# Six feed-forward blocks on one core: the order of VectorE's weight remainders and of its gating product

**Profile.** One profiled execution on the slowest core, in us unless ns is written; L12 is line 12 of the kernel. 1 busy time (PEld: TensorE's weight loads), 2 busy tenths in 40 slices (PEclk: granted clock), 3 DMA queues, 4 the chain that ended last, 5 costly groups with the idle time before them and its releaser, 6 DMA issues.

```text
span 2422.2 us, 49209 instructions
## 1 busy us (share of the span) xinstructions
PE 2369.4 (98%) x18954; PEld 2194.9 (91%) x18954; DVE 1753.7 (72%) x2918; ACT 1188.9 (49%) x1864; POOL 75.2 (3%) x149
## 2 busy tenths in 40 slices
PE   8999999999999999999999999999999999999998
PEld 6877877778998999998999998999889999988998
DVE  5788799988866875786766778665567657777665
ACT  5454522223555444556544556544556445566444
POOL 1000000000000000000400000000000000000000
PEclk9999999999999999999999999999999999999999
DMA  8433355555433555322455532455425554313553
GB/s 320 157 107 124 109 191 182 184 187 170 161 122 126 196 182 175 131 97 97 166 185 185 174 133 97 170 182 184 160 83 180 190 177 151 126 63 117 202 178 129
DMA packets 119716, 378.32 MB, mean 156 GB/s; under 512 B 11655, under 2 KB 29063, under 8 KB 119184
## 3 DMA queue, kind: packets, MB, share of 16 engines
q1 hardware_dynamic: 107040, 328.62, 39.6%
q0 software_dynamic: 12528, 47.62, 5.6%
HBM read 375.15 MB, written 1.05 MB: 155 GB/s over the span
## 4 chain that ended last, share of the span: by engine, by line
PE 78%; DVE 11%; issue 6%; ACT 3%; DMA 1%; DVEq 1%; SPq 0%; ACTq 0%
PE gb L633 20%; PE gb L635 20%; PE gb L634 20%; DVE w_lo L602 2%; DVE W L1711 1%; PE mb L635 1%; PE mb L633 1%; PE mb L634 1%; ACT w_hi L594 1%; DMA X<-in_x 1%; DVE W L1323 1%; DVE W L1324 1%; PE mb L1122 1%; PE mb L747 1%; PE gb L719 1%
## 5 line engine op out<-in xcount | busy, mean ns | idle before, releaser
L633 PE MATMUL gb<-Xs,w_hi 128*128 128x256 f32 (+1 forms) x3390 | 1027.2, 303 | 9.4 <-DVE w_lo L602 4.8
L635 PE MATMUL gb<-Xs,w_lo 128*128 128x256 f32 (+1 forms) x3390 | 1014.4, 299 | 0.0
L634 PE MATMUL gb<-Xs,w_hi 128*128 128x256 f32 (+1 forms) x3304 | 984.1, 298 | 0.0
L594 ACT ACTIVATE w_hi<-raw 128x1024 fp32r<-128x1024 f32 x578 | 606.9, 1057 | 668.6 <-PE gb L635 635.5
L602 DVE TENSOR_TENSOR w_lo<-raw,w_hi 128x1024 fp32r<-128x1024 f32 x578 | 701.3, 1223 | 201.0 <-ACT w_hi L594 192.8
L633 PEld LDWEIGHTS gb<-Xs,w_hi 128*128 128x128 f32 x3390 | 639.9, 189 | 58.2 <-issue 18.4
L635 PEld LDWEIGHTS gb<-Xs,w_lo 128*128 128x128 f32 x3390 | 639.6, 189 | 26.1
L634 PEld LDWEIGHTS gb<-Xs,w_hi 128*128 128x128 f32 x3304 | 623.9, 189 | 22.4 <-issue 1.0
L634 PE MATMUL gb<-Fs,w_hi 128*128 128x256 f32 (+1 forms) x966 | 277.9, 288 | 0.0
L633 PE MATMUL gb<-Fs,w_hi 128*128 128x256 f32 (+1 forms) x880 | 248.3, 282 | 0.7 <-ACT Pj L1860 0.7
L635 PE MATMUL gb<-Fs,w_lo 128*128 128x256 f32 (+1 forms) x880 | 247.4, 281 | 0.0
(11 more groups left out here) (486 smaller groups left out, 3255.1 us busy)
## 6 DMA issues: line engine op xcount, KB each, us to landing
raw<-in_up SPq DMA_DIRECT2D x260, 512.0 KB, 3.5
raw<-in_down SPq DMA_DIRECT2D x96, 512.0 KB, 3.6
R<-in_mod_later POOLq DMA_DIRECT2D x80, 512.0 KB, 3.8
raw<-in_gdn_in SPq DMA_DIRECT2D x64, 512.0 KB, 3.5
raw<-in_down SPq DMA_DIRECT2D x48, 384.0 KB, 3.9
raw<-in_hgrn_in SPq DMA_DIRECT2D x32, 512.0 KB, 4.3
raw<-in_ev_in SPq DMA_DIRECT2D x24, 512.0 KB, 4.2
raw<-in_gla_in SPq DMA_DIRECT2D x24, 512.0 KB, 4.0
```

The lines of the kernel that those rows point to most:

```text
L594: nc.scalar.activation(hi, raw[:, slot, 0:hi.shape[1]] if len(hi.shape) == 3 else like(raw[:, slot], hi), ACT.Identity).then_inc(*hi_ready ...
L633: nc.tensor.matmul(to, weight_block(w_slot, 0, k), x_hi, start=start, stop=False)
L634: nc.tensor.matmul(to, weight_block(w_slot, 0, k), x_lo, start=False, stop=False)
L635: return nc.tensor.matmul(to, weight_block(w_slot, 1, k), x_hi, start=False, stop=stop)
```

**Starting point.**

| what | value |
|---|---|
| time, median of 3 runs | 2419.97 us (2417.55 to 2424.59) |
| the profiled execution: its own time, its span | 2423.85 us, 2422.2 us |
| busy over the span: TensorE matmul, weight load, VectorE, ScalarE | 98%, 91%, 72%, 49% |
| layer 0, 293 to 535 us: TensorE busy, matmuls; VectorE busy | 241.17 of 242.00 us, 1031; 219.45 us |
| layer 1, 775 to 900 us: TensorE busy, matmuls; VectorE busy | 124.11 of 125.00 us, 1063; 107.06 us |
| TensorE's waits in 293 to 540 us, in 775 to 905 us | 0.8 us for a remainder (L602); 1.1 us for L1338 |
| gating product L1336 in the last four blocks (88) | idle before it 36.0 us in 75 cases, until TensorE |
| granted clock of TensorE in the two stretches | 1.00 |

**Reference program.**

```python
def conv_ffn(h, w_up, conv_w, conv_b, w_down):      # layers 0 and 1 of the first part
    a, b = jnp.split(h @ w_up, 2, axis=-1)
    a = dwconv3(a, conv_w) + conv_b                  # 3 taps along the tokens
    return (jax.nn.silu(a) * b) @ w_down

def swiglu(x, w_in, w_down):                         # four layers of the second part
    gate, up = jnp.split(x @ w_in, 2, axis=-1)
    return (jax.nn.silu(gate) * up) @ w_down
```

**Change tried.** In `pair(i)` of `dve_ffn`, which all six blocks use, the second remainder of each pair is made behind the instructions that take the pair out of the banks, no longer ahead of them. Nothing else differs.

```diff
@@ -1325,8 +1325,6 @@
                                                                  in1=t3[:, :, 1:T], op0=ALU.mult, op1=ALU.add))
                         nc.vector.scalar_tensor_tensor(out=t3[:, :, 0:T - 1], in0=a3[:, :, 1:T], scalar=tap[2],
                                                        in1=t3[:, :, 0:T - 1], op0=ALU.mult, op1=ALU.add).then_inc(*conv_done.inc())
-                    if not peeled or late:
-                        dve_tile(dve)
                     dve.wait_ge(*gemm_out.due("dve"))
                     dve.wait_ge(*silu_done.due("dve"))
                     gemm_taken.due("dve", 2)
@@ -1338,6 +1336,8 @@
                         nc.vector.tensor_tensor(hid[:, 1, jj, :], g, hid[:, 0, jj, :], ALU.subtract).then_inc(*gemm_taken.inc(1 if late else 2))
                     else:
                         nc.vector.tensor_tensor(Pj[:, jj, 0:n], g, bb, ALU.mult).then_inc(*gemm_taken.inc(2))
+                    if not peeled or late:
+                        dve_tile(dve)
                     if mods is not None and not isinstance(i, int):
                         for v in (2 * u, 2 * u + 1):
                             dve_mod_tile(dve, i * 4 + (MOD_TILES + mods + v), v)
```

**Outcome.** The edit cost 1.1% of the run time.

| | before | with the change |
|---|---|---|
| time, median of 4 runs each | 2422.28 us (2417.55 to 2425.22) | 2450.14 us (2447.85 to 2453.03) |
| ratio | 1 | 1.0114, 95% interval 1.0100 to 1.0128 |
| span of the profiled execution | 2422.2 us | 2451.3 us |
| VectorE busy | 1753.7 us, 72% | 1747.0 us, 71% |
| VectorE idle before the product, until ScalarE's SiLU, layers 0 and 1 | none | 17.7 us and 10.7 us |

The kernel became 1.1% slower, by 27.9 us. VectorE's instructions are the same in number (2918) and in length (1873 and 1872 us when they are added up; the busy time counts an overlap once); they stand idle in a new place. The two traces hold the same 18954 matmuls in the same order, so the n-th of one can be set against the n-th of the other. The table gives the start after the change less the start before; it is worked out from the two traces.

A forecast was written before the change was run, and what follows sets the result against it. TensorE hardly waits in the up projections, VectorE is almost as full; the SiLU wait lifts VectorE's round above TensorE's. 2420 + 13 (layer 0) + 5.5 (layer 1) = 2438.5 us; predicted 2438, 8 in 10 between 2428 and 2445.

The forecast's parts named there:

- The main cause: Layers 0 and 1: moving the 1.22 us remainder leaves VectorE idle for ScalarE's SiLU, some 0.78 and 0.57 us a pair.
- the lead of the ready weights: Layers 0 and 1: ready weights, at most a few us ahead, swallow about 3 and 1.5 us of the loss.
- the predicted 7 us without the lead: Layer 1: VectorE's round becomes 5.93 us, 0.33 over TensorE's 5.60; 7 us for 21 pairs.
- The gap of layer 0: Layer 0: 0.78 us idle per pair makes VectorE's round 12.03 us, 0.8 over TensorE's 11.23; 16 us for 20 pairs.
- The four later blocks: Later feed-forwards without convolution: VectorE has idle time, remainder still ready two tiles ahead; nothing, or 1 us for first pairs.
- The way to the other side: Banks come free about 0.6 us earlier per pair, remainders' lead absorbs stalls, time stays 2419 us; within 0.3%: chance 0.12.

**Why the prediction was right in kind and too low.**

**The main cause, which was forecast.** The kernel became slower because VectorE now stands idle for ScalarE's SiLU in each of the 44 pairs of layers 0 and 1, 17.7 and 10.7 us in all, where one remainder of a weight tile (1.22 us) used to fill that time. The remainder is the low part of a weight tile, which TensorE needs before it can begin the tile. VectorE's round for a pair of tiles grew from 11.25 to 12.15 us in layer 0, where TensorE needs 11.20, and from 5.36 to 5.91 us in layer 1, where TensorE needs 5.60. With the order left as changed and only the product's wait for the SiLU removed (it then takes the convolution's output, and the SiLU is left out of the result), the kernel took 2430.1 us instead of 2450.1 (2422.4 before); with a modulation tile put into the gap of layer 0, that layer cost 4.1 us instead of 19.6. VectorE takes its instructions in order: the remainder's inputs were there, but it stood behind a product that waited. (The product at 344.36 us waited from 343.56 on; the remainder behind it ran from 344.97, and ScalarE had made the high part that it takes by 333.82.) The Trainium skill says in "TensorE: Matmul & The Clock Gate", section "Architectural detail: the array is 16× 32×32, not 1× 128×128", that VectorE's queue is strictly first in, first out; the traces agree, with 0.81 us idle in each pair of layer 0 ahead of a product and a ready remainder.

**The term that failed: the lead of the ready weights.** The prediction took 3 us off layer 0's loss and 1.5 off layer 1's, since the remainders were thought to be some microseconds ahead of TensorE. They were not. The measured losses were 19.6 and 7.0 us, where it had 13 and 5.5. In layer 1 the predicted 7 us without the lead is what came. The missing lead stands in the timelines of before:

```profile
347.12 1.23 DVE L602 TENSOR_TENSOR w_lo<-raw,w_hi 128x1024 fp32r<-128x1024 f32 x1
348.40 0.19 PEld L633 LDWEIGHTS gb<-Xs,w_hi 128*128 128x128 f32 x1
348.60 0.39 PE L633 MATMUL gb<-Xs,w_hi 128*128 128x512 f32 x1
```

The remainder ends at 348.35, the first weight load of a new tile begins 0.05 us later, and the matmul still comes 0.23 us after the one before it (348.37), as usual. A list of waits shows it too: that of the kernel before has, for TensorE's weight loads in 290 to 520 us,

```profile
PEld gb L633 <- DVE w_lo L602: 3.7, 10, 1.3
```

The weight load of a new tile already waited for the remainder in every second pair. The prediction looked only at the matmuls' own waits, 0.8 us once, which hide it: a matmul that still runs covers the load's wait. With the change the same line reads

```profile
PEld gb L633 <- DVE w_lo L602: 20.2, 18, 1.3
```

Two pairs took 22.49 us on VectorE before, and 22.40 us on TensorE in a run in which half of the columns of the modulation tiles were left out, so that VectorE had 2.1 us less to do; in that run TensorE waited for nothing in layer 0, with the changed order and all. So VectorE set the pace of layer 0 before the change, by a hair, and whatever was added to its round came through whole, from the first pair on.

**The gap of layer 0, sized 0.12 us too small, and the clock behind it.** The prediction put the idle time of a pair at 0.78 us in layer 0, from the end of the SiLU less the start of the remainder. The period grew by 12.15 - 11.25 = 0.90 us. The product starts 0.14 us after the SiLU's end, and the 0.08 us by which an instruction that needs nothing of the one before overlaps it were lost. Over 20 rounds that makes 18.0 us at TensorE where 16 were forecast. The last two pairs, which have no modulation tiles, were rightly left out: VectorE's round is 0.9 us longer there too, but TensorE waits for nothing in them. The other 1.6 us of the 19.6 are a term that the prediction doesn't have. Behind TensorE's last wait, of 1.8 us at 534.6 to 536.46 us, the granted clock was 0.50 until 540 us, at matmuls that ran at 1.00 in the kernel before. None of the five other traces, where that wait is shorter or absent, has a fall there, but the traces have such falls at other places too, so that the longer wait brought this one about is not shown. In layer 1 the period of 5.93 us was forecast and 5.91 came, against TensorE's 5.60.

**The four later blocks.** They were put at nothing, or 1 us for their first pairs. It was 2.1 us: one step of about 0.5 us in each block's start, where the product waits for a late SiLU (2.1 us each, 8.5 in all, none before) and the remainder now stands behind it. For the other pairs the forecast held: VectorE is idle before the product until TensorE is through, 142.7 us in total after the change against 36.0 before, and no later pair shows a step. With the new order in these blocks alone the kernel took 2425.9 us against 2422.4.

**The way to the other side.** That the banks come free earlier made no odds: in layer 0 TensorE waited for remainders before and after, and in layer 1, where it had waited for a bank once at the start (1.1 us) and for nothing later, it now waits for a remainder at the start (1.8 us) and loses some 0.3 us at one tile of each later pair.

**The sum.** 19.6 + 7.0 + 2.1 = 28.7 us against 27.9 between the medians; forecast were 18.5, and 2438 us against 2450.14, above the top of the range at 2445. Of the 10.2 us that were missing from the loss, 4.5 are the lead, 2.0 the gap of layer 0, 1.6 the clock, and 2.1 the later blocks. The forecast also counted from 2420 us, where the median of before came to 2422.3.

**What to carry to other kernels.**

An instruction that needs nothing new is worth most exactly where its in-order engine would wait for another one. Moving it behind the waiting instruction costs the whole wait in each round if that engine's round is as long as the slowest one's, and nothing if the round, wait included, stays shorter: here 10.0 us against 11.2. In between it costs a part, as in layer 1, where 0.55 us were added to a round that was 0.24 us shorter, and 0.31 us a pair came through. Before a lead is subtracted from such a loss, look at the waits of the weight loads too: short waits that come back all along (here in every second round) mean that the lead is zero.

**What the runs showed of the hardware that was not expected.**

A VectorE instruction that waits for the one right ahead of it starts later than one that doesn't, in the loop of layer 0 by about 0.22 us: 0.14 us after its end (352.37 against 352.23 in the kernel without the SiLU wait) against 0.08 us before it (350.79 against 350.87 in the kernel before). Not all of it is the wait. In the loop the trace has a register instruction of VectorE's queue (FUSED_REGOPS, 0.057 us) between the two. In the two pairs that stand outside the loop the second instruction of the convolution, which waits for the first, has none and starts 0.04 us after its end (518.93 against 518.89 in the kernel before), so that the bare wait is worth about 0.12 us. The Trainium skill, in "VectorE: DVE Perf Modes", the section "The DRAIN you can't avoid", reports that eight copies in a row took the same time with a semaphore after each as with one after the last. No run here repeats that; here the place counts: with the linked product in place of the free remainder, VectorE's period in layer 0 went from 11.25 to 11.48 us.

TensorE's granted clock decides over part of what two traces differ by. At the same matmuls it was 0.50 in one and 1.00 in the other, for up to 3.0 us of difference at one place. In layer 0 such a fall came through whole (1.6 us). At the start of layer 1 two of the other kernels had one too (at 775 us with the halved modulation tiles, at 782 us with the modulation tile in the gap), and the layer still cost 7.0 us as without it: there VectorE set the pace behind it, and TensorE lacked in return the first five of the 21 small waits that it has there in the changed kernel.
